# The k half of the scan factors is multiplied on GpSimd instead of VectorE

## What was changed

The five multiplies of each unit that bring k into its factors (three levels, `KD` and `KE`) leave VectorE's "el" step and stand in a new "el" step of GpSimd's stream, which signals `r_pool`. TensorE's products and transposes, and VectorE's next write of `KK`, wait for that signal besides or in place of VectorE's own. The q half stays on VectorE.

```diff
--- before.py
+++ after.py
@@ -2592,7 +2592,7 @@
     L.bound_a, L.bound_d = sig("bound_by_act"), sig("bound_by_dve")
     L.ost_st = [dsig(f"b3_ost_st{i}", c.ost_out[i]) for i in range(3)]
     L.f_a, L.f_d = sig("forget_by_act"), sig("forget_by_dve")
-    L.r_pe, L.r_act, L.r_dve = sig("rec_pe"), sig("rec_act"), sig("rec_dve")
+    L.r_pe, L.r_act, L.r_dve, L.r_pool = sig("rec_pe"), sig("rec_act"), sig("rec_dve"), sig("rec_pool")
     L.qe_st, L.kv_st, L.o_st = [dsig(f"chain_q_st{i}") for i in range(4)], [dsig(f"chain_kv_st{i}") for i in range(2)], [dsig(f"rec_o_st{i}") for i in range(2)]
     L.vis_ld, L.v_ld = [dsig(f"att_ld{i}", H.b_ld[i]) for i in range(2)], [dsig(f"att_v_ld{i}", H.k_ld[i]) for i in range(2)]
     L.sg_ld, L.y_st = [dsig(f"att_gate_ld{i}", H.b_ld[2 + i]) for i in range(2)], [dsig(f"att_y_st{i}", H.dec_ld[i]) for i in range(2)]
@@ -3300,7 +3300,7 @@
             e.wait_ge(*c.by_act[u])
             e.tensor_scalar(f, f, L.lbv[:, a + 16 + hd:a + 17 + hd], L.lbv[:, a + 12 + hd:a + 13 + hd], ALU.mult, ALU.add).then_inc(*L.f_d.up(((tb, hd), "f", d)))
             if tb or hd:
-                e.wait_ge(*L.r_dve[first_of(tb, hd) - 4 + 2 * d + 1, "ke"])
+                e.wait_ge(*L.r_pool[first_of(tb, hd) - 4 + 2 * d + 1, "ke"])
             e.wait_ge(*L.f_d[(tb, hd), "f", d])
             e.tensor_scalar(L.KK[:, d, :], f, -1.0, 1.0, ALU.mult, ALU.add).then_inc(*L.f_d.up(((tb, hd), "k", d)))
         elif kind == "rq":
@@ -3362,15 +3362,10 @@
         to = L.QE[:, qs, :] if d else L.KE[:, s, :]
         e.tensor_tensor(v3(to, 128), v3(w, 128), end, op).then_inc(*L.r_dve.up((n, "dif", "l")))
         for lv, (B, x, kd, qsl, ksl) in enumerate(lvs):
-            e.wait_ge(*L.r_act[n, "k", lv])
-            e.tensor_tensor(kd[:, :, ksl], kd[:, :, ksl], v3(k, B)[:, :, ksl], ALU.mult).then_inc(*L.r_dve.up((n, "k", lv)))
             e.wait_ge(*L.r_act[n, "q", lv])
             e.tensor_tensor(x[:, :, qsl], x[:, :, qsl], v3(q, B)[:, :, qsl], ALU.mult).then_inc(*L.r_dve.up((n, "q", lv)))
         e.wait_ge(*L.r_act[n, "qd"])
-        e.tensor_tensor(L.KD[:, s, :], L.KD[:, s, :], k, ALU.mult).then_inc(*L.r_dve.up((n, "kd")))
         e.tensor_tensor(L.QD[:, s, :], L.QD[:, s, :], q, ALU.mult).then_inc(*L.r_dve.up((n, "qd")))
-        e.wait_ge(*L.r_act[n, "ke"])
-        e.tensor_tensor(L.KE[:, s, :], L.KE[:, s, :], k, ALU.mult).then_inc(*L.r_dve.up((n, "ke")))
         e.wait_ge(*L.r_act[n, "qe"])
         e.tensor_tensor(L.QE[:, qs, :], L.QE[:, qs, :], q, ALU.mult).then_inc(*L.r_dve.up((n, "qe")))
 
@@ -3578,6 +3573,16 @@
         k = s[0]
         if k == "split":
             w3_low(e, c, s[1])
+        elif k == "el":
+            n = s[1]
+            k = inputs_of(L, n)[1]
+            for lv, (B, x, kd, qs, ks) in enumerate(levels(L, n)):
+                e.wait_ge(*L.r_act[n, "k", lv])
+                e.tensor_tensor(kd[:, :, ks], kd[:, :, ks], v3(k, B)[:, :, ks], ALU.mult).then_inc(*L.r_pool.up((n, lv)))
+            for name, t in (("kd", L.KD), ("ke", L.KE)):
+                v = t[:, n % 2, :]
+                e.wait_ge(*L.r_act[n, "qd" if name == "kd" else "ke"])
+                e.tensor_tensor(v, v, k, ALU.mult).then_inc(*L.r_pool.up((n, name)))
         elif k == "wo_split":
             for q in range(s[1], s[1] + 4):
                 e.wait_ge(*L.wo_hi[q])
@@ -3634,6 +3639,7 @@
         for lv, (B, x, kd, qs, ks) in enumerate(levels(L, n)):
             h = B // 2
             e.wait_ge(*L.r_dve[n, "q", lv])
+            e.wait_ge(*L.r_pool[n, lv])
             for bl in range(256 // B):
                 i = bl * B % 128
                 k0 = i + ks.start if B > 32 else i
@@ -3644,12 +3650,13 @@
         e.matmul(p, c.zb[:, 0:128], c.zb[:, 0:256], start=False, stop=True)
         p = both[:, 256:512]
         e.wait_ge(*L.r_dve[n, "qd"])
+        e.wait_ge(*L.r_pool[n, "kd"])
         for j in range(2):
             ps = slice(j * 128, (j + 1) * 128)
             t = e.matmul(p[:, ps], L.KD[:, s, ps], L.QD[:, s, ps], start=True, stop=True)
         t.then_inc(*L.r_pe.up((n, "diag")))
         p = take_bank(e, c, ("kv", n), L.rb)
-        e.wait_ge(*L.r_dve[n, "ke"])
+        e.wait_ge(*L.r_pool[n, "ke"])
         for j in range(2):
             ps = slice(j * 128, (j + 1) * 128)
             t = e.transpose(p[:, ps], L.KE[:, s, ps], c.ident)
```

## What the kernel has to compute

```python
def hgrn2_chunk_scan(q, k, v, log_f):
    ...
    def step(S, inp):
        qc, kc, vc, gc = inp
        b = jnp.cumsum(gc, axis=2)
        b_last = b[:, :, -1:, :]
        o_inter = jnp.einsum('bhtd,bhde->bhte', qc * jnp.exp(b), S)
        diff = jnp.where(causal[:, :, None], b[:, :, :, None, :] - b[:, :, None, :, :], -jnp.inf)
        a = jnp.einsum('bhtd,bhtsd,bhsd->bhts', qc, jnp.exp(diff), kc)
        o_intra = jnp.einsum('bhts,bhse->bhte', a, vc)
        S = jnp.exp(b_last[:, :, 0, :, None]) * S + jnp.einsum('bhsd,bhse->bhde', kc * jnp.exp(b_last - b), vc)
        return S, o_inter + o_intra
...
def hybrid_layer_3(x, layer, ...):
    h = jnp.einsum('btd,de->bte', x, w_in) + b_in
    ...
    q_a, k_a, v_a, g_a, q_h, z_fwd, z_bwd, i_h, g_h = jnp.split(h, split_at, axis=-1)
    ...
    o_a = neighbourhood_attention(heads_a(q_a), heads_a(k_a), heads_a(v_a), rpb) * jax.nn.silu(g_a)
    ...
    logf_f, k_f = hgrn2_forget(heads_h(z_fwd), lb_fwd_logits, layer)
    logf_b, k_b = hgrn2_forget(heads_h(z_bwd), lb_bwd_logits, layer)
    o_fwd = hgrn2_chunk_scan(qh, k_f, ih, logf_f)
    o_bwd = flip(hgrn2_chunk_scan(flip(qh), flip(k_b), flip(ih), flip(logf_b)))
    ...
def reference(...):
    x = first_block(...)
    x = second_block(...)
    return third_block(...)
```

## The kernel as it stood

| What | Value |
|---|---|
| Median of 3 runs | 4660.12 us |
| Profiled execution, span | 4658.0 us |
| Busy in the span: TensorE, VectorE, ScalarE, GpSimd | 4329.3, 2779.1, 1814.1, 918.9 us |
| 3290 to 3580 us (second quarter): TensorE, VectorE, GpSimd busy | 278.64, 177.42, 88.87 of 290 us |
| 3580 to 3920 us (third quarter): the same | 321.31, 215.58, 88.98 of 340 us |
| 4060 to 4200 us (inside the last quarter): the same | 125.87, 105.69, 28.78 of 140 us |
| Multiplies of the k half on VectorE, L3366, L3370, L3373 | 58.3, 26.7, 26.6 us busy |

### One profiled run, no edit

One profiled execution on the slowest core, in us unless ns is written; L12 is line 12 of the kernel. 1 busy time (PEld: TensorE's weight loads), 2 busy tenths in 40 slices (PEclk: granted clock), 3 DMA queues, 4 the chain that ended last, 5 costly groups with the idle time before them and its releaser, 6 DMA issues.

```text
span 4658.0 us, 62946 instructions
## 1 busy us (share of the span) xinstructions
PE 4329.3 (93%) x24852; PEld 3514.2 (75%) x24884; DVE 2779.1 (60%) x4175; ACT 1814.1 (39%) x3254; POOL 918.9 (20%) x413
## 2 busy tenths in 40 slices
PE   7999999999899899999798979899999999899689
PEld 4888888889788777888666658778878778767467
DVE  5688888861666432244454447667465675477666
ACT  5111111111666521122323326555464564366453
POOL 2111111110333211110011111233232222221111
PEclk9999999999999999999899989999999999999789
DMA  4111111124444411112878782344443434444653
GB/s 166 50 50 50 55 59 51 51 77 127 153 131 133 145 50 52 60 62 80 273 247 282 248 287 73 117 127 139 129 128 122 133 113 132 135 126 115 200 186 127
DMA packets 640269, 587.17 MB, mean 126 GB/s; under 512 B 60444, under 2 KB 550752, under 8 KB 634986
## 3 DMA queue, kind: packets, MB, share of 16 engines
q1 hardware_dynamic: 590654, 496.92, 34.6%
q10 hardware_dynamic: 49324, 86.23, 5.0%
HBM read 403.16 MB, written 179.90 MB: 125 GB/s over the span
## 4 chain that ended last, share of the span: by engine, by line
PE 74%; DVE 8%; DMA 6%; ACT 5%; SPq 3%; issue 3%; POOL 0%; ACTq 0%; DVEq 0%; POOLq 0%
PE ps L226 10%; PE ps L227 10%; PE ps L228 10%; PE ps L251 3%; PE ps L253 3%; PE ps L252 3%; PE ps L3615 2%; PE ps L3616 2%; PE ps L3617 2%; PE ps L3734 1%; PE ps L239 1%; PE ps L240 1%; PE ps L241 1%; PE ps L2177 1%; DVE rec_x L3354 1%
## 5 line engine op out<-in xcount | busy, mean ns | idle before, releaser
L226 PE MATMUL ps<-hh,wsplit 128*128 128x512 f32 x2048 | 821.2, 401 | 8.7 <-DVE hl L1380 4.9
L227 PE MATMUL ps<-hl,wsplit 128*128 128x512 f32 x2048 | 809.1, 395 | 0.0
L228 PE MATMUL ps<-hh,wsplit 128*128 128x512 f32 x2048 | 808.3, 395 | 0.0
L956 DVE SCALAR_TENSOR_TENSOR conv_acc<-conv_in,pcol,conv_acc 128x1024 f32<-128x1024 f32 x480 | 687.5, 1432 | 14.8
L2838 POOL TENSOR_TENSOR w<-w_raw,w 128x1024 fp32r<-128x1024 f32 x144 | 352.1, 2451 | 944.0 <-ACT w L2832 944.0
L218 POOL TENSOR_TENSOR wsplit<-wraw,wsplit 128x1024 fp32r<-128x1024 f32 x72 | 204.9, 2857 | 1339.8 <-ACT wsplit L213 1339.8
L226 PEld LDWEIGHTS ps<-hh,wsplit 128*128 128x128 f32 x2048 | 386.6, 189 | 103.2 <-issue 7.5
L227 PEld LDWEIGHTS ps<-hl,wsplit 128*128 128x128 f32 x2048 | 390.4, 191 | 91.3 <-issue 4.3
L228 PEld LDWEIGHTS ps<-hh,wsplit 128*128 128x128 f32 x2048 | 389.2, 190 | 89.2
L3615 PE MATMUL ps<-h_hi,w 128*128 128x512 f32 x896 | 374.6, 418 | 4.4 <-DVE h_lo L3413 4.4
L3616 PE MATMUL ps<-h_lo,w 128*128 128x512 f32 x896 | 356.8, 398 | 0.0
(11 more groups left out here) (388 smaller groups left out, 9151.2 us busy)
## 6 DMA issues: line engine op xcount, KB each, us to landing
w_raw<-in_w_in SPq DMA_DIRECT2D x144, 512.0 KB, 4.1
wraw<-in_w_in SPq DMA_DIRECT2D x72, 512.0 KB, 3.8
sh<-hy_ak ACTq DMA_DIRECT2D x48, 512.0 KB, 5.6
g_tiles<-b_ost SPq DMA_DIRECT2D x80, 256.0 KB, 3.4
wo_raw<-in_w_out SPq DMA_DIRECT2D x32, 512.0 KB, 5.7
sh<-hy_ad ACTq DMA_DIRECT2D x32, 512.0 KB, 4.4
hy_kt<-sh SPq DMA_DIRECT2D x32, 512.0 KB, 7.1
hy_dd<-sh SPq DMA_DIRECT2D x32, 512.0 KB, 7.4
```

Source lines behind the costliest of these rows:

```text
L226: e.matmul(p[:, :], wh, c.HH[tb][:, k, :], start=k == 0, stop=False)
L227: e.matmul(p[:, :], wh, c.HL[tb][:, k, :], start=False, stop=False)
L228: t = e.matmul(p[:, :], wl, c.HH[tb][:, k, :], start=False, stop=k == 7)
L956: e.scalar_tensor_tensor(v, a[:, h * 1024 + j:(h + 1) * 1024 + j], c.convw(j, ch), v, ALU.mult, ALU.add) \
```

## Expected

TensorE, over 90% busy through most of the third block, was taken as the bound; last-quarter delays of 10 to 19 us, taken as 8 us on the likeliest path, gave 4668 us, range 4643 to 4692.

## Measured

Change in run time: +0.73%.

The changed kernel takes 4696.69 us (median of 4 runs, 4692.64 to 4699.19), the kernel before 4660.67 us (4 runs): a ratio of 1.0073, 95% interval 1.0054 to 1.0091. It is slower by 36 us, and outside the forecast range.

What follows compares the result with a forecast made beforehand.

Steps and rivals of the forecast that it cites:

- the two engines do not run side by side: VectorE beside GpSimd: three tensor_tensors take 3.31 us beside a weight split against 1.09 alone, so VectorE's q half is probably held up.
- GpSimd's time a unit: The moved multiplies on GpSimd: 0.4 us per 128 elements and 0.7 per 256, 2.5 us a unit, 160 us over 64 units.
- the 16.1 us of TensorE's waits: TensorE's waits for the normalised attention tile, at eleven places, said to lie mostly in the last quarter.
- up to 1.2 us: Net delay of VectorE per scan unit: 1.3 us saved by the moved multiplies, up to 2.5 us of stalls added.
- For the first three quarters the slack hides that: In the first three quarters, slack was to hide VectorE's net delay of up to 1.2 us per unit.
- The final size: Likeliest path: 8 us taken as the loss, since part of it falls where TensorE has slack.
- The sum for the last quarter: 16 units feeding divisions TensorE waits for, times about 0.6 to 1.2 us: 10 to 19 us.
- The way to the other side: VectorE held up little, division ends before the split, waits go: about 4635 us; chance of over 0.5% faster 0.11.

## Looking back

### Why the prediction was wrong

The forecast was 4668 us in a range of 4643 to 4692, and 4696.7 us were measured. The main cause of the 36 us: while GpSimd works on its multiplies, VectorE's differences and q multiplies of the same scan unit are held up (a q multiply of 128 elements takes 0.70 us instead of 0.28), and this scan step of VectorE grows until it no longer ends before the next weight split on GpSimd begins. In the last quarter a split follows in twelve of the sixteen units, about 4.4 us after the step's beginning. The mean step there took 4.31 us before and takes 6.60 us now, of which 1.84 us lie beside a split that before began when the step was over. In the twelve units with a split the step is now 7.1 to 7.2 us long, in the four without one 5.0 us. Behind the step come the softmax division or the attention output, and TensorE waits for one of them in each of the twelve.

- **That the two engines do not run side by side was right.** With the k half left on VectorE and GpSimd given copies of the same sizes on unrelated data, so that nothing waits for GpSimd, the kernel took 4696.9 us; with multiplies there it took 4755.8 us. The first equals the changed kernel's time partly by chance, as VectorE had more work and GpSimd less, but both show the loss without the hand-over. The hand-over itself costs nothing that shows: with the same five multiplies on GpSimd in another order (the two of 256 elements first, so that it starts when VectorE's step is nearly over) the kernel took 4648.4 us, with a step of 3.99 us. The Trainium skill (SBUF — State Buffer, "Who interferes with whom") says that a VectorE instruction with two inputs in SBUF contends with a GpSimd instruction that reads SBUF, and that the later one waits for the earlier to finish. The trace agrees: a q multiply that started 0.25 us behind a split of 2.53 us took 2.57 us, and copies on GpSimd, which read one input, hold VectorE up too.
- **GpSimd's time a unit was put too low**: 2.5 us were forecast from the sizes (three times 0.4 and twice 0.7 us are 2.6), 3.4 us were measured (three of 0.61 to 0.62, one of 0.77, one of 0.81 us). Part of the excess is that GpSimd too is held up: in the kernel with the order turned, its multiplies of 128 elements took a median of 0.46 to 0.48 us where VectorE was idle beside them.
- **The waits were looked for in the wrong place.** The prediction took the 16.1 us of TensorE's waits for the end of the division as lying mostly in the last quarter. Only 5.6 us of them, three of eleven, lie there, and 10.4 us in the second and third quarters. The last quarter's larger wait is put down to the reciprocal ahead of the division: 12.3 us in 13 waits, which the prediction did not count.
- **The delay of a unit, "up to 1.2 us", was mis-sized; this is the step that failed first.** It counted only the stalls by the new multiplies. The step of the last quarter grew by 2.29 us, 1.84 of them the split. The split was mentioned, as something that might land later on the division; it was not seen that the step had only about 0.1 us left (4.31 against 4.4 us) before the split would fall inside it. What TensorE sees is less than 2.29 us, as the split had held up one division before: in one unit of the last quarter TensorE's transposes began 6.99 us after the step's first difference before and 7.82 us now. In five of the twelve units it is the attention output that comes late; these five waits come to 11.9 us, where TensorE's waits for the divisions of the same units came to 5.6 us before.
- **TensorE's clock was left out of the sum.** In the scan part of the last quarter, 20 us longer, 12.7 us are idle time and 7.3 us are the same matmuls taking longer: the granted clock fell from 0.98 to 0.94 of full speed on average, with stretches at the lower of its two levels (1.2 GHz). In the 4 us behind a wait of 2.32 us it was 0.62, where behind a wait of 0.84 us before the change it was 1.00, and the four q-k products took 2.93 us against 1.58. Over the twelve steps, the 4 us behind TensorE's wait have a mean clock under 0.8 in seven now, against two before. The length of the single wait does not decide it: behind one of 2.93 us the clock stayed at 1.00, and before the change one of 1.84 us had 0.59 behind it.
- **"For the first three quarters the slack hides that" was wrong.** With the k half of the last quarter alone put back on VectorE, 12 us of the loss remained (4670.9 us, ratio 1.0023, interval 1.0011 to 1.0035). Most of it is in the first quarter. There the changed kernel is 8 us longer: 4.6 are busy time of nearly the same number of matmuls at a mean clock of 0.98 against 1.00, and 3.4 are idle, as TensorE's waits for VectorE's state update and for the attention's bias went from 10.6 to 14.0 us. The steps of the first three quarters grew by 0.5 to 0.7 us.
- **The final size was a discount without a row behind it.** The sum for the last quarter came to 10 to 19 us and was then cut to 8 on the thought that part of it falls where TensorE has slack. Uncut it would have pointed to 4670 to 4679 us. That 19 is near the 20 us measured in the last quarter's scan part is luck: the sum had sixteen units, no split inside the step and no clock, and of the 20 us 7.3 are clock.
- **The way to the other side exists, but not in this order of the work.** The prediction said that if VectorE is held up little, the division ends before the split starts and the time falls to about 4635 us. With the two multiplies of 256 elements first this came about: the split starts about 6.0 us after the step's beginning, behind both divisions, TensorE's waits for the division in the scan part fall from 14.6 to 1.5 us, and the kernel takes 4648.4 us.

That the loss does not go by the amount of work moved is shown by its parts: the two multiplies of 256 elements alone on GpSimd gave 4652.8 us (ratio 0.9982), the three of 128 alone 4665.0 us (1.0014), all five 4696.7 us. The steps of the last quarter, 4.12, 4.53 and 6.60 us, end before, at and beyond the start of the split, which stands at 4.4 to 4.7 us. That the length of the step against this point decides is read from these runs together; none moved the split alone. Not settled is how the 12 us of the first three quarters divide between stalls and clock in each unit, and how much of the clock's share would stay if the waits were spread otherwise; no run held the clock apart.

### What to carry to other kernels

Before moving elementwise work from VectorE to GpSimd, look in the timeline at what VectorE does in those same microseconds, and at what GpSimd instruction comes next: here work moved to a GpSimd that was only 20% busy cost 36 us, and the same instructions reordered to start when VectorE was nearly done gave back 48, part of it because they also pushed the next long GpSimd instruction behind the divisions. Where a long GpSimd instruction starts at a fixed time, measure how much the VectorE chain ahead of it has left before it; here 0.7 us of hold-up (steps of 5.0 us in place of 4.3 where no split follows) were enough to put 2.4 us of split into the chain, and 0.2 us were not. A wait that TensorE gains may also come with a lower clock, so compare busy time for equal matmul counts as well as idle time.

### What the runs showed of the hardware that was not expected

- A GpSimd copy holds VectorE up as well as a multiply does, but less, as it is shorter (0.36 us against 0.51 us at 128 elements). With the same five instructions beside VectorE's unchanged work, VectorE's k multiplies of 128 elements took a mean of 0.36 to 0.39 us beside copies and 0.66 to 0.75 us beside multiplies, against 0.28 to 0.31 us without either.
- The hold-up goes both ways. GpSimd's multiply of `KD` (256 elements) took a mean of 0.77 us in the changed kernel, 0.98 us with the order turned, and 1.38 us in the kernel in which only the two of 256 elements were on GpSimd and VectorE made both the k and the q multiplies of the levels.
- VectorE's state update, with one operand in PSUM, is not held up: in the kernel before, it (two SBUF operands and one PSUM operand, the decay being a scalar column; 128 elements) had a median of 347 ns alone and 348 ns beside a GpSimd instruction, while the convolution's scalar_tensor_tensor on SBUF alone went from 1285 to 3310 ns.
